# Transposed projections and the output projection as three fp32r products

### What does this kernel compute?

```python
for layer in range(DEPTH):
    mod = (cond @ w_ada[layer] + b_ada[layer])[:, None, :]
    sh1, sc1, g1, sh2, sc2, g2 = jnp.split(mod, 6, axis=-1)
    hmix = rms_norm(x, norm_mix[layer]) * (1.0 + sc1) + sh1
    proj = hmix @ w_in[layer]            # 1024 -> 2944: 23 tiles of 128 columns
    qa, ka, va, qr, kr, vr, gr, us = jnp.split(proj, splits, axis=-1)
    att = chunk_attention(hs(qa), hs(ka), hs(va), rel_bias[layer])
    ret = retention(hs(qr), hs(kr), hs(vr), gr)
    ssm = s5_ssm(us, ...)
    merged = jnp.concatenate([_rms(att), ret.astype(jnp.float32), _rms(ssm)], axis=-1)
    merged = (merged * merge_gain[layer].astype(jnp.float32)).astype(x.dtype)
    x = x + g1 * (merged @ w_out[layer])  # 1024 -> 1024: 8 tiles
    hffn = rms_norm(x, norm_ffn[layer]) * (1.0 + sc2) + sh2
    x = x + g2 * peer(hffn, ...)          # expert stage, not touched
```

### What was edited?

The projections 4 to 13 of layer 0 and 2 to 13 of layer 1, and all of w_out, become three fp32r matmuls for each block of inputs. ScalarE writes each weight tile's high part, GpSimd the low part into the ring tile's own memory of before (`RINGL`), and the product waits for it. VectorE makes the low part of h (eight subtractions, ScalarE the high part) and both parts of the merged activations. The decay tables are loaded later, after tile 17, and several buffers and semaphores are merged.

```diff
+                def three_passes(out, hi, n, xh, xl, ks=range(KT), waits=None):
+
+                    lo = RINGL[:, ring_pos(l, n)[0], :].rearrange("p (k n) -> p k n", n=P)
+                    for i, k in enumerate(ks):
+                        if waits:
+                            pe.wait_ge(waits, l * KT + i + 1)
+                        mm(out, hi[:, k, :], xh[:, k, :], start=(i == 0), stop=False)
+                        mm(out, hi[:, k, :], xl[:, k, :], start=False, stop=False)
+                        last = mm(out, lo[:, k, :], xh[:, k, :], start=False, stop=(i == KT - 1))
+                    return last
...
+                    else:
+                        pe.wait_ge(w_split, split_at(l, j))
+                        if j == SPLIT_FROM[l]:
+                            pe.wait_ge(mh_split, (l + 1) * KT)
+                        last = three_passes(PS[:, bank, 0:T], WIH[:, j % 3, :, :], j, MHH, MHL)
...
-                pe.wait_ge(mt_ev, 2 * l + 2)
                 for d in range(KT):
-                    w = tile(TILE_OUT + d)
-                    for k in range(KT):
-                        last = mm(ps[:, d * T:(d + 1) * T], w[:, k, :], MT[:, k, :], start=(k == 0), stop=(k == KT - 1))
-                    last.then_inc(wo_mm, 1)
+                    pe.wait_ge(w_split, split_at(l, TILE_OUT + d))
+                    o = W_OUT_AT[d] * T
+                    three_passes(ps[:, o:o + T], WOH[:, d % 4, :, :], TILE_OUT + d, MTH, MTL, MT_ORDER,
+                                 mt_split if d == 0 else None).then_inc(wo_mm, 1)
...
+                def weight_low(j):
+
+                    slot, _ = ring_pos(l, j)
+                    hi = WIH[:, j % 3, :, :] if j < 14 else WOH[:, (j - TILE_OUT) % 4, :, :]
+                    pool.wait_ge(w_hi, split_at(l, j))
+                    gp.tensor_tensor(RINGL[:, slot, :].rearrange("p (k n) -> p k n", n=P),
+                                     RING[:, slot, :].rearrange("p (k n) -> p k n", n=P), hi.bitcast(F32),
+                                     ALU.subtract).then_inc(w_split, 1)
...
+                if l:
+                    weight_low(2)
+                    weight_low(3)
 
                 pool.wait_ge(f_done, l + 1)
...
                 last.then_inc(cf_done, 1)
+                pool.wait_ge(cf_done, l + 1)
+                for j in range(4, 14):
+                    weight_low(j)
+                for d in range(KT):
+                    weight_low(TILE_OUT + d)
...
+                act.wait_ge(h_done, (l + 1) * KT)
+                for k in range(KT):
+                    if k == 4:
+                        taken(0)
+                    mix_high(k)
+                taken(1)
+                if l:
+                    weight_high(3)
+                weight_high(4)
+                for j in range(2, 13):
                     taken(j)
-                if l == 0:
-                    for step in range(4):
-                        trig(0, 1, step)
-                for j in range(5, 13):
-                    taken(j)
+                    if 5 <= j + 3 < 14:
+                        weight_high(j + 3)
+                    if l == 0 and j == 4:
+                        for step in range(4):
+                            trig(0, 1, step)
...
+                for d in range(2):
+                    weight_high(TILE_OUT + d)
                 for part, ks in enumerate((MT_FIRST, MT_LAST)):
                     act.wait_ge(mt_mm, 2 * l + part + 1)
                     for k in ks:
-                        last = fn(MT[:, k, :], ps[:, MT_AT[k]:MT_AT[k] + T], ACT.Copy,
-                                  scale=COLS[:, l, C_GAIN + k:C_GAIN + k + 1])
-                    last.then_inc(mt_ev, 1)
+                        fn(MT[:, k, :], ps[:, MT_AT[k]:MT_AT[k] + T], ACT.Copy,
+                           scale=COLS[:, l, C_GAIN + k:C_GAIN + k + 1]).then_inc(mt_ev, 1)
+                for d in range(2, KT):
+                    weight_high(TILE_OUT + d)
...
                 norm(2 * l, AMP)
+                for k in range(KT):
+                    dve.wait_ge(mh_hi, l * KT + k + 1)
+                    v.tensor_tensor(MHL[:, k, :], HT[:, k, :], MHH[:, k, :].bitcast(F32), ALU.subtract).then_inc(mh_split, 1)
...
+                for i, k in enumerate(MT_ORDER):
+                    dve.wait_ge(mt_ev, l * KT + i + 1)
+                    v.tensor_copy(MTH[:, k, :], MT[:, k, :]).then_inc(mt_hi, 1)
+                    dve.wait_ge(mt_hi, l * KT + i + 1)
+                    v.tensor_tensor(MTL[:, k, :], MT[:, k, :], MTH[:, k, :].bitcast(F32), ALU.subtract).then_inc(mt_split, 1)
```

More of the change, by code:

```diff
@@ L70 @@
 A_TOP = 11
+A_RING = 11
 A_GATE = 9
@@ L195, in trunk @@
         KEPT = nc.dram_tensor("gelu_kept", (L, P, AHEAD, T), F32, kind="Internal").ap()
-        SCR = at("scratch_row", 43008, [P, D])
+        SCR = at("scratch_row", 42496, [P, AW])
+        RINGL = at("weight_ring_lo", 34816, [P, 4, D], F32R)
+        MHH = at("mix_h_hi", 7936, [P, KT, T], F32R)
+        MHL = at("mix_h_lo", 14848, [P, KT, T], F32R)
+        WIH = at("w_in_hi", 11776, [P, 3, KT, P], F32R)
+        WOH = at("w_out_hi", 43008, [P, 4, KT, P], F32R)
+        MTH = at("merged_T_hi", 12544, [P, KT, T], F32R)
+        MTL = at("merged_T_lo", 0, [P, KT, T], F32R)
         ANGLE = [at("angles", 44032, [P, 4, T]), at("next_angles", 28672, [P, 4, T])]
@@ L239, in trunk @@
         in_const = sem("const_loaded")
-        in_mix = sem("mix_tables_loaded")
+        in_mix = sem("rope_and_bias_loaded")
+        in_dec = sem("decays_loaded")
+        mh_hi = sem("mix_h_hi_done")
+        mh_split = sem("mix_h_split")
+        w_hi = sem("weight_hi_done")
+        w_split = sem("weight_split")
         in_sub = sem("subkeys_loaded")
@@ L262, in trunk @@
         h_hi = sem("h_hi_done")
[L263 to L266, removed]
+        mvar = sem("head_and_merge_var_done")
+        mstd = sem("head_and_merge_std_done")
         h_split = sem("h_split_done")
@@ L299, in trunk @@
         mt_ev = sem("merged_T_taken")
+        mt_hi = sem("merged_T_hi_done")
+        mt_split = sem("merged_T_split")
         wo_mm = sem("w_out_product")
@@ L338, in trunk @@
         s_sum = sem("expert_scores_summed")
-        in_ahead = [sem(f"u_ahead_loaded_{a}") for a in range(A_TOP)]
+        in_ahead = [sem(f"u_ahead_pair_loaded_{a}") for a in range((A_RING + 1) // 2)]
         in_late = [sem(f"u_ahead_late_loaded_{i}") for i in range(2)]
@@ L374, in trunk, with ahead_loaded @@
         LATE_STORES = [len(range(i, A_GATE, 4)) for i in range(4)]
+        def ahead_loaded(l, a):
+            pair = a % A_RING // 2
+            tiles = [b // A_RING for b in range(A_TOP) if b % A_RING // 2 == pair]
+            return in_ahead[pair], 16 * (l * len(tiles) + sum(b <= a // A_RING for b in tiles))
         TILE_IN, TILE_OUT, TILE_Q = 0, IN_TILES, IN_TILES + KT
@@ L386, in trunk, with split_at @@
         N_PROJ = 20
+        SPLIT_FROM = (4, 2)
+        N_SPLIT = [14 - j + KT for j in SPLIT_FROM]
+        def split_at(l, j):
+            return sum(N_SPLIT[:l]) + (j - SPLIT_FROM[l] if j < 14 else j - TILE_OUT + 14 - SPLIT_FROM[l]) + 1
+        MT_ORDER = MT_FIRST + MT_LAST
+        W_OUT_AT = [14, 15, 0, 1, 2, 3, 4, 5]
         block = ctx.enter_context(nc.Block())
@@ L449, in _ @@
                 sp.dma_start(ROPE[:, :, :], rope_c).then_inc(in_mix, 16)
-                sp.dma_start(DEC0[:, :, :], decay_c[:, 0:NH * T].rearrange("p (h t) -> p h t", h=NH)).then_inc(in_mix, 16)
-                sp.dma_start(DEC1[:, :, :], decay_c[:, NH * T:].rearrange("p (h t) -> p h t", h=NH)).then_inc(in_mix, 16)
                 sp.dma_start(BIAS[:, :, :], bass.AP(rel_bias.tensor, l * NH * 513 + 129,
@@ L464, in _ @@
                     stream(n)
+                    if n == 17:
+                        sp.dma_start(DEC0[:, :, :], decay_c[:, 0:NH * T].rearrange("p (h t) -> p h t", h=NH)).then_inc(in_dec, 16)
+                        sp.dma_start(DEC1[:, :, :], decay_c[:, NH * T:].rearrange("p (h t) -> p h t", h=NH)).then_inc(in_dec, 16)
                     while l == 0 and m < ADA_BEHIND[min(n, len(ADA_BEHIND) - 1)]:
@@ L471, in _ @@
                         for a in range(A_TOP):
-                            sp.dma_start(RAWU[a][:, :, :], u_tab[l, NM + a].rearrange("p (k n) -> p k n", n=P)).then_inc(in_ahead[a], 16)
+                            sp.dma_start(RAWU[a][:, :, :], u_tab[l, NM + a].rearrange("p (k n) -> p k n", n=P)).then_inc(in_ahead[a // 2], 16)
                         ahead_late(0)
@@ L608, in project @@
                         pe.wait_ge(proj_ev, l * N_PROJ + j - 2)
-                    w = tile(j)
-                    for k in range(KT):
-                        if j == 0:
-                            pe.wait_ge(h_done, l * KT + k + 1)
-                        last = mm(PS[:, bank, 0:T], w[:, k, :], HT[:, k, :], start=(k == 0), stop=(k == KT - 1))
+                    if j < SPLIT_FROM[l]:
+                        w = tile(j)
```

(55 more changed lines are left out.)

### Where does the old version spend its time?

One profiled execution on the slowest core, in us unless ns is written; L12 is line 12 of the kernel. 1 busy time (PEld: TensorE's weight loads), 2 busy tenths in 40 slices (PEclk: granted clock), 3 DMA queues, 4 the chain that ended last, 5 costly groups with the idle time before them and its releaser, 6 DMA issues.

```text
span 2109.4 us, 34074 instructions
## 1 busy us (share of the span) xinstructions
PE 2024.2 (96%) x11188; PEld 1742.2 (83%) x11188; DVE 1572.2 (75%) x3436; ACT 1081.3 (51%) x1703; POOL 258.5 (12%) x309
## 2 busy tenths in 40 slices
PE   4998999999999999999999989999999999999998
PEld 4788989888888888888778989898888888888876
DVE  8883889766788888887656358996676767678854
ACT  3223338654776766666522142585555555554443
POOL 2002439200000000000010043690000000000000
PEclk9999999999999999999999999999999999999998
DMA  9366311355778877555443362114555565555561
GB/s 369 133 261 259 121 54 52 136 180 197 261 290 294 295 280 280 189 180 208 164 168 110 106 244 81 66 64 172 190 188 189 204 214 198 189 188 181 179 233 60
DMA packets 115595, 391.66 MB, mean 186 GB/s; under 512 B 12736, under 2 KB 20800, under 8 KB 115008
## 3 DMA queue, kind: packets, MB, share of 16 engines
q1 hardware_dynamic: 115520, 390.69, 51.9%
HBM read 384.35 MB, written 6.29 MB: 185 GB/s over the span
## 4 chain that ended last, share of the span: by engine, by line
PE 62%; DVE 22%; issue 7%; ACT 3%; DMA 3%; DVEq 1%; SPq 1%; POOL 1%; ACTq 0%
PE ps L868 23%; PE ps L859 12%; PE ps L861 5%; PE ps L613 5%; DVE v_lo L1678 3%; DVE next_w_ada_ring L1723 3%; DVE u_lo L1673 3%; PE ps L626 3%; PE ps L754 2%; DVE onehot_gate L1657 2%; PE ps L830 2%; DMA weight_ring<-in_w_q_dram 2%; DVE gated L1686 2%; ACT gelu L1220 2%; DVE gelu L1682 1%
## 5 line engine op out<-in xcount | busy, mean ns | idle before, releaser
L859 PE MATMUL ps<-h_hi_lo,u_hi 128*128 128x512 f32 x1728 | 629.0, 398 | 8.3 <-DVE u_lo L1673 8.1
L861 PE MATMUL ps<-h_hi_lo,u_lo 128*128 128x256 f32 x1512 | 424.6, 281 | 0.0
L859 PEld LDWEIGHTS ps<-h_hi_lo,u_hi 128*128 128x128 f32 x1728 | 325.2, 188 | 79.0 <-issue 6.5
L861 PEld LDWEIGHTS ps<-h_hi_lo,u_lo 128*128 128x128 f32 x1512 | 286.3, 189 | 8.1
L1673 DVE TENSOR_TENSOR u_lo<-weight_ring,u_hi 128x1024 fp32r<-128x1024 f32 x216 | 263.7, 1222 | 22.0 <-ACT u_hi L1209 18.8
L868 PE MATMUL ps<-v_hi,gated_hi 128*128 128x512 f32 x864 | 272.2, 396 | 5.6 <-DVE gated_lo L1692 4.6
L868 PE MATMUL ps<-v_lo,gated_hi 128*128 128x512 f32 x864 | 268.4, 392 | 0.0
L868 PE MATMUL ps<-v_hi,gated_lo 128*128 128x512 f32 x864 | 266.4, 390 | 0.0
L1678 DVE TENSOR_TENSOR v_lo<-weight_ring,v_hi 128x1024 fp32r<-128x1024 f32 x216 | 263.3, 1219 | 0.5 <-ACT v_hi L1214 0.5
L1214 ACT ACTIVATE v_hi<-weight_ring 128x1024 fp32r<-128x1024 f32 x216 | 227.4, 1053 | 52.8 <-PE ps L868 52.6
L1209 ACT ACTIVATE u_hi<-weight_ring 128x1024 fp32r<-128x1024 f32 x216 | 227.6, 1055 | 4.6 <-DMA weight_ring<-in_u_tab_dram 3.9
(11 more groups left out here) (318 smaller groups left out, 3209.0 us busy)
## 6 DMA issues: line engine op xcount, KB each, us to landing
weight_ring<-in_u_tab_dram SPq DMA_DIRECT2D x224, 512.0 KB, 4.4
weight_ring<-in_v_tab_dram SPq DMA_DIRECT2D x216, 512.0 KB, 3.5
next_w_ada_ring<-in_w_ada_dram SPq DMA_DIRECT2D x56, 512.0 KB, 4.5
weight_ring<-in_w_in_dram SPq DMA_DIRECT2D x46, 512.0 KB, 3.6
w_ada_ring<-in_w_ada_dram SPq DMA_DIRECT2D x40, 512.0 KB, 7.8
v_tail<-in_v_tab_dram SPq DMA_DIRECT2D x40, 512.0 KB, 4.8
weight_ring<-in_w_q_dram SPq DMA_DIRECT2D x32, 512.0 KB, 3.5
u_ahead<-in_u_tab_dram SPq DMA_DIRECT2D x22, 512.0 KB, 8.6
```

The costliest lines, as they stand in the source:

```text
L859: last = mm(both, UH[:, b, k, :], HB[:, :, k, :], start=(k == 0), stop=(k == KT - 1))
L861: mm(PS[:, 4 + b, 0:T], UL[:, b, k, :], HH[:, k, :], start=False, stop=False)
```

### How fast was the old version?

| what | value |
|---|---|
| time, median of three | 2112.27 us |
| profiled execution, its own time | 2111.2 us |
| its span | 2109.4 us |
| busy PE / DVE / ACT / POOL | 2024.2 / 1572.2 / 1081.3 / 258.5 us |
| L613, transposed projections, fp32, x448 | 102.3 us busy |
| L754, w_out, fp32, x256 | 57.8 us busy |
| L963, GpSimd low part of one w_q tile, 128x1024 | 2378 ns each |
| stretch 44 to 85 us (layer 0): PE / DVE / POOL busy | 41.00 / 38.57 / 5.03 us |
| stretch 85 to 154 us (layer 0): PE / DVE / POOL busy | 63.48 / 56.78 / 0.00 us |
| stretch 1085 to 1126 us (layer 1): PE / DVE / POOL busy | 41.00 / 35.97 / 0.00 us |
| stretch 1126 to 1192 us (layer 1): PE / DVE / POOL busy | 62.97 / 35.42 / 0.00 us |

### What happened to the run time?

The edit cost 3.2% of the run time.

The changed kernel takes 2181.72 us (median of four, 2179.08 to 2182.79) against 2112.82 us before: a ratio of 1.032, 95% interval 1.0302 to 1.0338, so 69 us slower. The profiled execution took 2182.75 us, with a span of 2180.8 us.

The account below looks back on a forecast made before the run. The prediction saw the chain of waits along TensorE with VectorE nearly as full, so faster projections could gain only VectorE's small waits. Terms +9 +3 -4 = +8 us gave 2120 us, range 2099 to 2134 us.

Parts of the forecast that it names:

- +9 us for layer 0's projections: Layer 0's projections: would end about 9 us later, from 8 us of GpSimd delay and a VectorE chain ending 1.6 us later.
- +3 us for layer 1's: Layer 1's projections: would end about 3 us later, with the late start of tile 4.
- -4 us for w_out: Output product w_out: about 2 us saved per layer, 4 us in all, with the w_q load then binding.
- 0.9 us of delay for each of about nine low parts: VectorE's rounds beside GpSimd's weight subtractions: each holds VectorE up 0.9 us, 8 us in a layer.
- the slack: Layer 1's projections: VectorE had waited for TensorE about 4 us more than layer 0's 1.92 us.
- VectorE was the bound: Projections, 44 to 85 us: VectorE busy 38.57 of 41 us, so faster projections gain only waits such as 1.92 us.
- The eight subtractions of h: Layer 0, before the rounds: eight more VectorE subtractions of about 0.44 us each, 3.5 us.
- the start of the first one: w_out's first tile: waits about 4 us for eight splits and two weight parts ahead of them on ScalarE.
- The rival, weights that come too late for a ring of four tiles: Projections: TensorE waits on load, high part, low part; with memsets time stays above 2170 us. From an experiment, no chance given.
- The strongest way to the other side: GpSimd gives way: layer 0 even, layer 1 gains 6 us, w_out 4, about 2102 us; faster overall had 0.34.

### Why was the prediction wrong?

The direction was forecast, slower, but by 8 us (2120, range 2099 to 2134) where 69 us were measured. The forecast added +9 us for layer 0's projections, +3 us for layer 1's and -4 us for w_out. The profiles show +27, +20 and +11 us, and 10 us at the start of layer 1's mixer that had no term.

**Main cause: GpSimd's subtraction stops VectorE.** Of the weights' low parts, 38 subtractions of 128x1024 on GpSimd, about twenty run beside VectorE's rounds of rotations and scans. Nineteen VectorE operations of the rounds, all with two inputs in SBUF, grew by about 2.1 us each, a scan from 0.66 to 2.83 us, 40 us in all, of the 47 us that the projections lost. With the subtraction replaced by two memsets (1.97 us with their gap against 2.38 us), every wait kept, the kernel took 2136.2 us, 45.5 us less. With twenty such subtractions added to the kernel before, whose results nobody needed, it took 2144.7 us, 29 us more. Taking the read away removes most of the loss, and adding the subtractions alone brings stretched operations of the same kind and size about, seventeen of them.

The SBUF page of the Trainium skill ("SBUF — State Buffer", section "Who interferes with whom") says that a VectorE instruction with two SBUF inputs contends with a GpSimd instruction that reads SBUF, and not with one that only writes it. The trace agrees: 2.83 us beside the subtraction, 0.66 to 0.69 us beside the memset.

**The step that failed: 0.9 us of delay for each of about nine low parts.** The prediction saw that the two engines hold each other up, from a short GpSimd operation that took 0.46 us alone and 1.32 us beside VectorE. It then put 0.9 us of delay on VectorE for each low part, without a reason of its own; the figure is that of the short operation's loss (1.32 less 0.46 us). A VectorE operation that meets a running subtraction waits for nearly all of it, 2.1 of 2.38 us, and nearly every one of the low parts met one. At 2.1 us nine and ten collisions are 19 and 21 us, where the sum had 8 us in each layer. The short operation showed how long GpSimd waits for VectorE. What VectorE would wait had to be scaled with GpSimd's instruction, which is five times as long here.

**Layer 1's projections: +3 us forecast, +20 measured.** Besides the size of a collision, the slack was put too high. The forecast had VectorE wait about 4 us longer for TensorE there than in layer 0. Ahead of the second round it had waited 4.10 us in all, 1.92 us in layer 0, which is 2.2 us more.

**VectorE was the bound: right, and more so than said.** The prediction held that faster projections bring at most VectorE's small waits (1.92 us in layer 0). Cutting the same tiles to three quarters in the kernel before, 19 us less of TensorE, made it 4 us faster (ratio 0.9979, 0.9968 to 0.9991). Its profile, of the slowest of its ten runs, shows the projections' stretch no shorter. Two things were missed. The wait in layer 0 did not shrink (2.14 us after 1.92): it is the way from VectorE's last product through TensorE's next step and back, and it stood at 1.9 to 2.6 us in layer 0 of every kernel profiled here. And the granted clock: behind a wait of 2.7 us for VectorE, TensorE's mean clock up to the end of the stretch was 0.80 where it had been 1.00, and a tile cut to twelve instructions took 4.95 us where the full one of sixteen had taken 3.65 us.

**The eight subtractions of h: 3.5 us forecast, about 6 measured.** From the norm of layer 0 to the first round it took 19.4 us after the change and 13.1 before. The subtractions themselves are 3 us. The rest is waiting for ScalarE (1.08 and 2.31 us of idle VectorE), which makes the high parts and stops halfway for TensorE's first projection.

**w_out: -4 us forecast, +11 measured.** The faster matmuls came as forecast, one every 0.12 us at the full clock. What was mis-sized was the start of the first one, put at about 4 us. Counted from ScalarE's last gate, the merged activations were ready after 4.1 us before the change, and the last of their splits was done after 15.3 us behind it. The splits, of 0.30 and 0.44 us, met GpSimd's first four subtractions, and four of the sixteen took 1.24 to 2.45 us. In layer 0 three dot products of 1.14 us took 3.34 us as well, ahead of the update of x. With w_out's three products alone, and all projections in fp32, the kernel took 2126.2 us, 11 us above the one before. With memsets for the low parts w_out's stretch was 0.8 and 1.1 us longer than before: even with the read gone it gave nothing. The last split was still done only after 11.0 us, with seven of the eight casts held up by a memset; TensorE, which had waited for the splits, did its next matmuls every 0.21 us, at the lower clock, and the chain of waits went on over the load of w_q (5.07 us in layer 0). The forecast's own terms don't add up either: 5 us saved less 4 us at the start leave 1 us a layer, and not the 2 that it counted.

**Not seen: the early high part in layer 1, 8 to 10 us.** In the changed kernel ScalarE makes one weight tile's high part ahead of layer 1's norm, but the tile's load only starts when the experts end, and the squares of the norm queue behind it: 5.36 us of load and 1.06 us of copy, then a sum of squares of 6.97 us where 5.26 us had done. Moving that one instruction behind the norm made the kernel 10 us faster (2171.8 us). The line stood in the full change, though not among the cuts of it that are shown, and the prediction had no term for it.

**The rival, weights that come too late for a ring of four tiles,** holds only for a small part. In the changed kernel VectorE waited 2.24 us for TensorE between its rounds, in both layers, no more than the way through TensorE takes. With the collisions gone it waited 7.81 us in layer 1, 4.10 us before the change, because tile 4's low part stands behind GpSimd's work for the state-space model. That is 4 us. The strongest way to the other side, that GpSimd gives way and costs VectorE next to nothing, is ruled out by the 2.83 us scans.

What stays open: how 1.7 us more in layer 0 between the projections and w_out and 1.2 us more at the very start come about. The first is there with memsets for the low parts and with w_out's three products alone (1.5 us each), so it belongs neither to the collisions nor to the rewritten projections; the kernel before with shorter tiles, which has nothing of the change, shows 2.2 us more there. Where the 4 us of the kernel with shorter tiles came from is open too. And no kernel was built in which VectorE makes the low parts itself.

### What carries over to other kernels?

An idle GpSimd is no free engine beside a VectorE that sets the pace: before giving it work, count the VectorE operations with two inputs in SBUF that will run beside it, and charge one of them for each GpSimd instruction, with nearly its whole length: here nineteen operations grew by 2.1 us beside some twenty subtractions of 2.38 us. Before making TensorE's work shorter, look for the engine that it waits for next. Here that was VectorE, which waited only 2 to 4 us for TensorE between its rounds, so 19 us of shorter tiles brought 4. And on an engine that works in order, a preparation placed early can hold up all that stands behind it, as 10 us did here: see when its data can have arrived before placing it ahead of something urgent.

### What did the runs show of the hardware?

- The hold-up goes both ways and is not shared. A scan of 128x256 took 0.66 us or 2.75 to 2.83 us, nothing between in the rounds of the changed kernel. GpSimd's subtraction took 2.34 us at best and up to 3.35 us among the rounds: the one at 75.94 us took 3.32 us, beside a VectorE product that ended 1.12 us after its start, which fits a wait for that product. So in a row of subtractions each let one VectorE operation through.
- A VectorE cast from fp32 to fp32r, with one SBUF input, is held up as well: 0.28 us alone, 2.44 us beside GpSimd's subtraction, and still 0.66 us beside a GpSimd memset of about a microsecond that reads nothing, while the two-input subtraction next to it kept its 0.43 us there. The stretched casts that started at 161.38, 162.58 and 163.62 us ended 0.14 to 0.15 us after the memset beside them. The Trainium skill ("SBUF — State Buffer", section "Who interferes with whom") says that a cast can enter a mode that uses both port pairs, and that it then contends with GpSimd, whichever comes second being blocked until the other is done. These ends agree with it.
- TensorE's clock: a sum of squares of 32 small matmuls took 6.97 us after 5.9 us of idling. After 0.7 us of idling it took 3.83 us in the kernel with tile 2's high part behind the norm and 5.26 us in the kernel before, so the idling just ahead does not settle it alone.
